# Twenty-eight small block loads moved from SyncE's queue to ScalarE's in an eight-core DeltaNet and ConvFFN kernel

## The chip, the cores and the metric

One Trainium2 chip; the program runs on eight of its cores at once, each on its own slice of the latent tokens, with no traffic between cores. The time is device microseconds of the slowest core.

## The reference, cut to what matters

Two layers over 1024 latent tokens (width 1024) with 256 context tokens. Layer 0 mixes with a bidirectional gated DeltaNet, layer 1 with multi-scale pooling, and each is followed by a ConvFFN. The DeltaNet is the part that matters here. It works on chunks: for each chunk and head a unit lower triangular matrix is solved, and a state is carried from chunk to chunk.

```python
kk = jnp.einsum('bhncd,bhnmd->bhncm', k, k)
t_mat = jnp.where(strict, beta[..., None] * kk * decay_mat, 0.0) + jnp.eye(C, dtype=jnp.float32)
...
sol = lax.linalg.triangular_solve(t_mat, rhs, left_side=True, lower=True, unit_diagonal=True)
...
def step(S, xs):
    q_c, qk_c, u_c, w_c, k_c, gl_c = xs
    v_new = u_c - jnp.einsum('bhcd,bhde->bhce', w_c, S)
    o = jnp.einsum('bhcd,bhde->bhce', q_c, S) + jnp.einsum('bhcm,bhme->bhce', qk_c, v_new)
    S = S * jnp.exp(gl_c)[..., None, None] + jnp.einsum('bhcd,bhce->bhde', k_c, v_new)
    return S, o
```

## The kernel before, in words

**Stages.** Every core does five things in a row: the modulation vectors and the norm; the projections of k and v over all tokens, and of q and z over its own window; the chain over the chunks; the output projection; two ConvFFNs with the pooling between them. The chunk is 128 tokens, and a core has 15 chunks ("units": context forward and backward, its own window forward and backward, and seven slots of the other cores' tokens). Beside the projections each unit is prepared: the matrix beta * kk * decay of all eight heads (tile `nt`) goes to a scratch in device memory (`nt_scratch`).

**The triangular inverse.** A 128x128 matrix is inverted in two steps. Its four 32x32 diagonal blocks are inverted on VectorE column by column (`inv_work`, lines L732 to L754), many blocks side by side: partition = (unit of a set, block, head), free axis = 32x32. Units come in four sets (4, 4, 4 and 3 units), and two sets at a time make a pair: tiles `blk`, `inv`, `outer` for the one, `blkb`, `invb`, `outerb` for the other. `blk_load` (line L671) brings the blocks in: for each unit of a set four DMAs of 32 KB, each 8 heads x 32 rows x 128 bytes out of `nt_scratch`. So the second pair takes 16 DMAs into `blk` and 12 into `blkb`, 28 in all. The first pair is inverted during the window projections. The second pair is inverted inside the first three units of the chain: `spare(n, place)` puts columns 0 to 9, 10 to 19 and 20 to 30 between VectorE's own steps of units 0, 1 and 2. The inverses go back to scratch, and `chain_load` reads them as diagonal blocks `E` and `ET` from the fifth unit of the chain on.

**The chain.** For each unit: ScalarE takes exp of the decay row (`eg`, L926); TensorE multiplies `LU` and `ET` (L851), ScalarE copies that to `MT` (L931); TensorE L866, VectorE `Y` (L968); TensorE L875, ScalarE `Z` (L942); TensorE L882, VectorE `UI` (L974); GpSimd makes `ke` (L813) and the decayed state `SG` (L823); TensorE L889, ScalarE `R` (L945); TensorE L904, ScalarE or VectorE `VN`; TensorE L910, and VectorE adds `SG` to give the new state (`SA`, L992). The next unit needs that state.

**What sets the order.** Each engine runs its own list in program order, and nothing passes a waiting instruction on the same engine. `meet` (line L325) is a barrier of the four computing engines; SyncE only waits for its count. SyncE issues almost every DMA; ScalarE issues only the 16 loads of the window's weights (`wqb`, L573). In VectorE's list of unit 0 stand `Y`, then `spare(0, 0)`, whose first instruction (memset of `inv`, L732) waits for all 28 block loads, then `UI`.

**SyncE's list around the change.** The two inverse stores of the first pair; the loads of units 0 and 1 (`chain_load`: one `LU` of 512 KB, four `ET` and four `E` of 32 KB, `k`, `v` and `eg` of 512 KB each); the 28 block loads; a wait for the barrier; four rows of the late modulation weights (`astc`, 512 KB each, L364); then `chain_load` of unit 2, whose `LU` and `ET` wait only for L851 of unit 0.

Of the kernel before, what the change touches and what calls it, by code (L numbers as in the profile page):

```python
# [143 lines left out]
def need(eng, sem, value):  # L144

    if value > 0:
        eng.wait_ge(sem, value)
# [24 lines left out]
def build(nc, xT, xw, small_in, const_in, c_rows, ada_c, ada_t, w_units, w_down, outT, kd, vd, gcd, ntd, gid, xd, xtd):  # L172
# [20 lines left out]
    with es:  # L193
# [129 lines left out]
        def meet(eng, n):  # L323

            eng.drain().then_inc(phase_end, 1)  # L325
            eng.wait_ge(phase_end, 4 * n)
# [25 lines left out]
        def cut_hi(act, u):  # L352
            act.wait_ge(w_loaded[u % 2], 16 * (u // 2 + 1))
            need(act, p_made, 3 * (u - 1))
            act.activation(wh[u % 2][:, :], wraw[u % 2][:, :], ACT.Copy).then_inc(w_hi, 1)  # L355
# [216 lines left out]
        def load_win(eng, i):  # L572
            eng.dma_start(wqb[i % NQB][:, :], w_units[W_CUT + i]).then_inc(wq_loaded[i % NQB], 16)  # L573
# [16 lines left out]
        def win_act(act, i):  # L590
            act.wait_ge(wq_made, i + 1)
            if i + NQB < NWU:
                load_win(act, i + NQB)
            if i == 0:
                act.wait_ge(p_conv, 2 * HEADS)
                act.wait_ge(l_done, HEADS)
            if i < HEADS:
                act.activation(qpad[:, i * WINW:(i + 1) * WINW], bank(i % 2, WINW), ACT.Copy).then_inc(wq_pad, 1)
            else:
                act.activation(z_v[:, i - HEADS, :], bank(i % 2, WN), ACT.Silu).then_inc(wq_pad, 1)  # L600
            if i == NWU - 1:
                act.wait_ge(wq_conv, HEADS)
                act.activation(q_all, q_all, ACT.Silu).then_inc(wq_silu, 1)
                act.wait_ge(wq_silu, 1)
                act.activation(qsq[:, 0:HEADS * WN], q_all, ACT.Square).then_inc(wq_sq, 1)
                act.wait_ge(wq_sum, 1)
                for j, (o, w) in enumerate(RP):
                    act.activation(qrs[:, o:o + w], bank(2 + j, w), ACT.Ln, bias=sc(C_EPS)).then_inc(wq_ln, 1)
                act.wait_ge(wq_ln, 3)
                act.activation(qrs[:, 0:HEADS * WN], qrs[:, 0:HEADS * WN], ACT.Exp, scale=-0.5).then_inc(wq_rs, 1)  # L610
# [49 lines left out]
        def blk_load(sp, s):  # L660

            if s >= 2:
                sp.wait_ge(s_["inv_turned"], s - 1)
            if s == 1:
                sp.wait_ge(p_made, 3 * W_CUT)
            for n, u in enumerate(SETS[s]):
                sp.wait_ge(nt_stored[u % 2], 16 * (u // 2 + 1))
                for b in range(NB):
                    src = ntd[u, b * BLK:(b + 1) * BLK].rearrange("i (h c) -> h i c", h=HEADS)[:, :, b * BLK:(b + 1) * BLK]
                    o = n * BLK + b * HEADS  # L670
                    sp.dma_start(inv_bufs(s)[0][o:o + HEADS, :].rearrange("p (i j) -> p i j", i=BLK), src).then_inc(blk_loaded[s], 16)  # L671
# [88 lines left out]
        def chain_load(sp, n):  # L760
            u, r = CHAIN[n], n % 2
            s, at = set_of(u)
            q = c_loaded[r]

            for t, src, x in ((ET, xtd, "mt_made"), (E, xd, "y_read")):
                sp.wait_ge(inv_stored[s], 32)
                need(sp, s_[x], 2 * nfull(n - 1))
                if t is E:
                    need(sp, s_["vn_made"], 2 * (n - 1))
                if t is ET and u not in REST_U:  # L770
                    sp.dma_start(LU[r][:, :], ntd[u]).then_inc(q, 16)
                for b in range(NB):
                    o = at * BLK + b * HEADS
                    if t is E or u not in REST_U:
                        sp.dma_start(v8(t[r])[b * BLK:(b + 1) * BLK, :, b * BLK:(b + 1) * BLK],  # L775
                                     src[s, o:o + HEADS].rearrange("h (i j) -> i h j", i=BLK)).then_inc(q, 16)
            need(sp, s_["ke_made"], n - 1)
            need(sp, s_["r_made"], 2 * (n - 1))
            need(sp, s_["qk_read"], 2 * nwin(n - 1))
            need(sp, s_["qd_made"], nwin(n - 1))  # L780
            sp.dma_start(v8(k2[r]), kd[:, :, SRC[u]:SRC[u] + P].rearrange("h p c -> p h c")).then_inc(q, 16)
            sp.dma_start(v8(vv[r]), vd[:, :, SRC[u]:SRC[u] + P].rearrange("h p c -> p h c")).then_inc(q, 16)
            sp.dma_start(eg[r][:, :], gcd[u:u + 1, :].to_broadcast([P, BW])).then_inc(q, 16)
            if u in QCOL:
                sp.dma_start(gi[r][:, :], gid[wins_before(u)]).then_inc(q, 16)
# [369 lines left out]
        def _(sp):  # L1155
# [51 lines left out]
                inv_store(sp, n)  # L1207
            for n in range(2):
                chain_load(sp, n)
            for b in range(2, 4):  # L1210
                blk_load(sp, b)
            sp.wait_ge(phase_end, 4 * 1)
            for n in range(len(CHAIN)):
                if 2 <= n + 1 < len(CHAIN):
# [59 lines left out]
        @block.scalar  # L1274
        def _(act):
            act.wait_ge(start_loaded, 64)
            act.activation(sc(C_SILU, 2 * KT), sc(C_COND, 2 * KT), ACT.Silu).then_inc(ada_silu, 1)
            for t in (srow, srowc):
                act.activation(t[:, :], t[:, :], ACT.Silu).then_inc(ada_silu, 1)
            act.activation(sc(C_ALOG, 16), sc(C_ALOG, 16), ACT.Exp)  # L1280
            for k in range(KT):
                act.wait_ge(x_loaded[k // 2], 16)
                need(act, n_sum, k - 1)
                act.activation(nsq[k % 2][:, :], xsv[:, k, :], ACT.Square).then_inc(n_sq, 1)
            cut_hi(act, 0)
            act.wait_ge(n_sum, KT)
            for i, (o, w) in enumerate(PIECES):
                act.activation(nrs[:, o:o + w], bank(i, w), ACT.Ln, bias=sc(C_EPS), scale=1.0 / D).then_inc(n_self, 1)
            act.wait_ge(n_self, 3)
            act.activation(nrs[:, :], nrs[:, :], ACT.Exp, scale=-0.5).then_inc(n_rs, 1)  # L1290
            act.wait_ge(mods_done, 1)
            for k in range(KT + 1):
                if k < KT:
                    act.wait_ge(n_tp if k % 2 else n_t, k // 2 + 1)
                    need(act, n_lo, k - 2)
                    need(act, n_win, k - 2)
                    y = ny[k % 3]
                    b = lambda who: sc(C_ME + 2 * k + who)
                    act.activation(y[:, 0:CTXW], xsv[:, k, 0:CTXW], ACT.Identity, bias=b(1), scale=sc(C_A + KT + k))
                    act.activation(y[:, CTXW:], xsv[:, k, CTXW:], ACT.Identity, bias=b(0), scale=sc(C_A + k)).then_inc(n_y, 1)  # L1300
                if k:
                    act.wait_ge(n_m, 2 * k)
                    act.activation(pxhv[:, k - 1, :], ny[(k - 1) % 3][:, :], ACT.Copy).then_inc(n_hi, 1)
                    act.activation(hinv[:, k - 1, :], ny[(k - 1) % 3][:, WIN0:], ACT.Copy).then_inc(n_win, 1)
            for v in range(NSLOT):
                if v == W_CUT - 1:
                    act.wait_ge(w_lo, W_CUT)
                    for i in range(2):
                        load_win(act, i)
                proj_act(act, v)  # L1310
                if v == W_CUT - 1:
                    for i in range(2, NQB):
                        load_win(act, i)
            for i in range(NWU):
                win_act(act, i)
                if i in EV_WIN:
                    prep_act(act, EV_WIN[i])
            meet(act, 1)
            for n in range(len(CHAIN)):
                chain_act(act, n)  # L1320
            meet(act, 2)

            for o, w in RP:
                act.activation(rrow[:, o:o + w], oT[:, o:o + w], ACT.Square).then_inc(r_sq, 1)
            for i, (o, w) in enumerate(RP):
                act.wait_ge(r_sum, i + 1)
                act.activation(rrow[:, o:o + w], bank(i, w), ACT.Ln, bias=sc(C_EPS), scale=1.0 / DK).then_inc(r_ln, 1)
            for i, (o, w) in enumerate(RP):
                act.wait_ge(r_ln, i + 1)
                act.activation(rrow[:, o:o + w], rrow[:, o:o + w], ACT.Exp, scale=-0.5).then_inc(r_rs, 1)  # L1330
            for i, f in ((0, 0), (1, None), (2, 1)):
                wnorm_act(act, i)
                if f is not None:
                    ffn_act(act, f)
# [325 lines left out]
```

## Time and profile before

| | us |
|---|---|
| median of 3 timed runs | 1225.55 |
| lowest and highest of them | 1221.7, 1243.44 |
| span of the profiled execution, slowest core (5) | 1234.9 |
| span of its fastest core (7) | 1200.8 |

The profiled execution is one execution by itself. What is recorded of it is the span from the first to the last instruction of each core; its slowest core's span stands 9.35 us above the median of the timed runs and inside their range. The rows are of core 5 unless they name another core, in us from the start of that core's span. SPq and ACTq are the stretches in which SyncE's and ScalarE's sequencers issue a DMA; "x8" is the number of instructions merged into a row.

### The profile page before, as it was taken

Reading aid. Unit: us, or ns where it says so; the run is one execution under the profiler, and the core shown is the slowest. Engines: PE = TensorE matmul, PEld = TensorE weight load, DVE = VectorE, ACT = ScalarE, POOL = GpSimd, SP = SyncE. Lnnn points to the kernel's source line nnn. Section 1 sums busy time; section 2 is a strip of 40 time slices with the busy share of each in tenths; the row PEclk is TensorE's granted clock in tenths of the full one; section 3 lists DMA queues with packets and bytes.
Section 4 is the critical chain, followed back from the end, with each engine's and each line's share of the span. In section 5 each row is a group of like instructions: output and inputs, shape, how many; then the busy total and the mean of one; then the engine's idle time right before and its main releaser. Section 6 shows DMA issues by size and latency. Waiting matters only on the chain.

```text
span 1234.9 us, 16584 instructions; the slowest of 8 cores (1200.8 to 1234.9 us)
## 1 busy us (share of the span) xinstructions
PE 972.5 (79%) x6274; PEld 898.7 (73%) x6274; DVE 750.1 (61%) x1864; ACT 405.9 (33%) x734; POOL 210.3 (17%) x134
## 2 busy tenths in 40 slices
PE   1927798999977684575578788977777999949998
PEld 0315796889867674475578788877767999949998
DVE  3375899999859977693497577865542232063320
ACT  1355135657534333224233343431132111022110
POOL 0051101012024323512121323332200000000000
PEclk9966898888878896787788899998888999979999
DMA  9804325443258587868632887775559772946834
GB/s 292 273 1 134 122 72 157 130 141 113 62 144 191 146 244 202 255 196 221 143 102 84 240 269 237 229 251 178 193 159 368 261 271 75 352 187 232 293 107 154
DMA packets 143990, 231.05 MB, mean 187 GB/s; under 512 B 51567, under 2 KB 99815, under 8 KB 141863
## 3 DMA queue, kind: packets, MB, share of 16 engines
q1 hardware_dynamic: 141607, 221.60, 57.7%
q10 hardware_dynamic: 2304, 8.39, 2.2%
q8 instruction: 50, 0.82, 0.3%
q14 instruction: 29, 0.24, 0.1%
HBM read 204.57 MB, written 25.39 MB: 186 GB/s over the span
## 4 chain that ended last, share of the span: by engine, by line
PE 44%; DVE 22%; DMA 12%; issue 8%; SPq 7%; ACT 4%; POOL 2%; DVEq 0%; ACTq 0%; POOLq 0%
PE ps L473 8%; PE ps L1088 7%; PE ps L1092 7%; PE ps L1101 7%; DVE acc L547 5%; DMA astc<-ada_t_in 4%; DMA adac<-ada_c_in 3%; DVE acc L545 2%; SPq L775 2%; PE ps L480 2%; PE ps L1515 2%; DVE astg L370 1%; SPq L671 1%; PE ps L875 1%; PE ps L904 1%
## 5 line engine op out<-in xcount | busy, mean ns | idle before, releaser
L473 PE MATMUL ps<-pxh,wh 128*128 128x446 f32 (+1 forms) x408 | 172.3, 422 | 30.3 <-DVE pxl L1382 30.3
L547 DVE SCALAR_TENSOR_TENSOR acc<-pad,small,acc 128x132 f32<-128x132 f32 (+2 forms) x576 | 193.6, 408 | 2.0
L473 PE MATMUL ps<-pxl,wh 128*128 128x446 f32 (+1 forms) x408 | 159.0, 390 | 0.0
L473 PE MATMUL ps<-pxh,wl 128*128 128x446 f32 (+1 forms) x408 | 158.9, 389 | 0.0
L473 PEld LDWEIGHTS ps<-pxh,wh 128*128 128x128 f32 x408 | 85.6, 210 | 45.1 <-issue 26.6
L1088 PE MATMUL ps<-wide,wgu 128*128 128x148 f32 (+1 forms) x704 | 94.8, 290 | 12.7 <-DVE wide L1072 12.7
L1088 PEld LDWEIGHTS ps<-wide,wgu 128*128 128x128 f32 x704 | 90.3, 197 | 13.1 <-DVE wide L1072 13.1
L718 PE MATMUL ps<-k 128*128 128x128 f32 x240 | 43.8, 357 | 71.0 <-DVE nt L708 51.9
L359 POOL TENSOR_TENSOR wl<-wraw,wh 128x1024 fp32r<-128x1024 f32 x17 | 45.2, 2658 | 312.2 <-ACT wh L355 245.0
L718 PEld LDWEIGHTS ps<-k 128*128 128x128 f32 x240 | 41.2, 265 | 74.1 <-issue 53.7
L473 PEld LDWEIGHTS ps<-pxl,wh 128*128 128x128 f32 x408 | 85.7, 210 | 10.5 <-issue 5.7
L1092 PE MATMUL ps<-wide,wgu 128*128 128x148 f32 (+1 forms) x704 | 92.8, 286 | 0.0
L473 PEld LDWEIGHTS ps<-pxh,wl 128*128 128x128 f32 x408 | 85.2, 209 | 5.6
L1092 PEld LDWEIGHTS ps<-wide,wgu 128*128 128x128 f32 x704 | 89.1, 195 | 0.0
L370 DVE CUSTOM_DVE_ANT_0 astc<-astc,srow 128x1024 f32<-128x1024 f32 x48 | 64.3, 1342 | 35.4 <-DMA astc<-ada_t_in 35.0
L1101 PE MATMUL ps<-hid,wdn 128*128 128x148 f32 (+1 forms) x704 | 84.1, 282 | 1.0 <-issue 1.0
L1101 PEld LDWEIGHTS ps<-hid,wdn 128*128 128x128 f32 x704 | 83.7, 191 | 1.4 <-issue 1.4
L1130 DVE TENSOR_SCALAR facc<-fpad,small 128x148 f32<-128x148 f32 (+1 forms) x44 | 12.9, 292 | 116.3 <-ACT fpad L1111 116.3
L699 ACT ACTIVATE decay<-decay,col_gc 128x128 f32<-128x128 f32 x120 | 36.7, 388 | 77.1 <-POOL decay L685 77.0
L685 POOL TENSOR_TENSOR decay<-gcr,const 128x1024 f32<-128x1024 f32 x15 | 45.7, 3046 | 79.8 <-DMA gcr<-gc_scratch 79.6
L708 DVE SCALAR_TENSOR_TENSOR nt<-ps,col_beta,decay 128x128 f32<-128x128 f32 x120 | 32.5, 341 | 41.0 <-ACT decay L699 30.6
L499 ACT ACTIVATE pad<-ps 128x446 f32<-128x446 f32 (+1 forms) x48 | 25.6, 534 | 94.5 <-PE ps L473 94.5
(229 smaller groups left out, 1756.3 us busy)
## 6 DMA issues: line engine op xcount, KB each, us to landing
wgu<-w_units_in SPq DMA_DIRECT2D x49, 1024.0 KB, 6.1
astc<-ada_t_in SPq DMA_DIRECT2D x48, 512.0 KB, 8.1
wdn<-w_down_in SPq DMA_DIRECT2D x16, 1408.0 KB, 11.2
astg<-ada_t_in SPq DMA_DIRECT2D x32, 512.0 KB, 5.8
k<-k_scratch SPq DMA_DIRECT2D x30, 512.0 KB, 6.3
wraw<-w_units_in SPq DMA_DIRECT2D x17, 512.0 KB, 8.0
wqb<-w_units_in ACTq DMA_DIRECT2D x16, 512.0 KB, 6.4
gcr<-gc_scratch SPq DMA_DIRECT2D x15, 512.0 KB, 10.6
```

The source lines that it names most:

```text
L359: pool.tensor_tensor(wl[u % 2][:, :], wraw[u % 2][:, :], wh[u % 2][:, :].bitcast(F32), ALU.subtract).then_inc(w_lo, 1)
L370: dve.tensor_tensor_reduce(t[:, :], t[:, :], srow[:, :], 1.0, 0.0, ALU.mult, ALU.add, sc(C_ML + n)).then_inc(a_used, 1)
L473: mm = pe.matmul(out, wt[v % 2][:, k * P:(k + 1) * P], x, start=k == 0 and n == 0, stop=k == KT - 1 and n == 2)
L499: act.activation(pad[v % 2][:, o:o + w], src, ACT.Copy).then_inc(p_read, 1)
L547: ins = dve.scalar_tensor_tensor(a[:, o:o + w], p_[:, o + j:o + j + w], wt, a[:, o:o + w], ALU.mult, ALU.add)
L685: pool.tensor_tensor(v8(G[u % 2]), v8(gcr[u % 2]), m(K_SB if u in BACK else K_SF), ALU.add).then_inc(s_["g_masked"], 1)
L699: ins = act.activation(G[u % 2][:, hs(h)], G[u % 2][:, hs(h)], ACT.Exp, bias=colu("gc", u, h))
L708: ins = dve.scalar_tensor_tensor(nt[u % 2][:, hs(h)], ps[:, 6 * HALF + h * P:6 * HALF + (h + 1) * P], colu("beta", u, h), G[u % 2][:, hs(h ...
L718: mm = pe.matmul(ps[:, 6 * HALF + h * P:6 * HALF + (h + 1) * P], k1[u % 2][:, hs(h)], k1[u % 2][:, hs(h)], start=True, stop=True)
L1088: mm = pe.matmul(bank(2 * (j % 2), gn), w[:, k * P:(k + 1) * P], wide_v[:, k, go:go + gn], start=k == 0, stop=k == KT - 1)
L1092: mm = pe.matmul(bank(2 * (j % 2) + 1, un), w[:, UNIT + k * P:UNIT + (k + 1) * P], wide_v[:, k, uo:uo + un], start=k == 0, stop=k == KT - 1)
L1101: mm = pe.matmul(bank(4 + m % 2, un), wdn[i % NDN][:, k * P:(k + 1) * P], hid_v[:, k, 0:un], start=k == 0, stop=k == FT - 1)
```

## The change

The 28 block loads of the second pair leave SyncE's list, where they stood behind the loads of units 0 and 1, and enter ScalarE's, behind the barrier that ends the projections and ahead of everything that ScalarE does in the chain. Nothing else changes; tiles, sizes, semaphores and waits are the same.

```diff
@@ sync
             for n in range(2):
                 chain_load(sp, n)
-            for b in range(2, 4):
-                blk_load(sp, b)
             sp.wait_ge(phase_end, 4 * 1)
@@ scalar
             meet(act, 1)
+            for b in range(2, 4):
+                blk_load(act, b)
             for n in range(len(CHAIN)):
                 chain_act(act, n)
```

ScalarE's list from the last activation of the window projections (`pad`, L610) to the first of the chain, before:

```order
L610 ACTIVATE pad_81<-pad_81 128x1184 [waits q_sums_read]
L926 ACTIVATE eg_128<-eg_128 128x1024 [waits c_loaded0,phase_end]
L931 ACTIVATE MT<-ps 128x512 [waits s_mt_made] x2
L937 ACTIVATE KDEC<-ps,col_kdec 128x128 [waits s_kt_made]
L937 ACTIVATE KDEC<-ps,col_kdec 128x128 x3
```

and the difference to it that the change makes:

```order
 L610 ACTIVATE pad_81<-pad_81 128x1184
+L671 DMA blk<-nt_scratch 8x32x32 x16
+L671 DMA blkb<-nt_scratch 8x32x32 x12
 L926 ACTIVATE eg_128<-eg_128 128x1024
 L931 ACTIVATE MT<-ps 128x512 x2
```

The 28 DMAs now stand between the barrier and `eg` of unit 0, with all of ScalarE's work of the chain behind them. SyncE's list, from the last two loads of unit 1 to the first load of unit 2, as difference:

```order
 L782 DMA v_127<-v_scratch 128x8x128
 L783 DMA eg_129<-gc_scratch 128x1024
-L671 DMA blk<-nt_scratch 8x32x32 x16
-L671 DMA blkb<-nt_scratch 8x32x32 x12
 L364 DMA astc_151<-ada_t_in 128x1024
 L364 DMA astc_152<-ada_t_in 128x1024
```

and what follows there now, with its waits:

```order
L364 DMA astc_154<-ada_t_in 128x1024 [waits a_used]
L771 DMA LU_122<-nt_scratch 128x1024 [waits s_mt_made,inv_stored1]
L775 DMA ET_120<-invt_scratch 32x8x32 x4
L775 DMA E_118<-inv_scratch 32x8x32 [waits s_vn_made,s_y_read,inv_stored1]
```

The four `astc` loads and the `LU` of unit 2 come up by the 28 places; `E` of unit 2 still waits for `VN` of unit 0.

## Rows read from the trace of the kernel before

**Rows 1.** The page: the chain that ended last, shares of the span by line.
```profile
PE ps L473 8%; PE ps L1088 7%; PE ps L1092 7%; PE ps L1101 7%; DVE acc L547 5%; DMA astc<-ada_t_in 4%; DMA adac<-ada_c_in 3%; DVE acc L545 2%; SPq L775 2%; PE ps L480 2%; PE ps L1515 2%; DVE astg L370 1%; SPq L671 1%; PE ps L875 1%; PE ps L904 1%
```
**Rows 2.** The chain of waits in time, 560 to 800 us: start, us, what.
```profile
578.02 0.56 SPq L671
...
597.11 5.14 DMA blkb<-nt_scratch
```
**Rows 3.** Timeline, chain start to state of unit 0: start, us, engine line, [idle before].
```profile
576.96 1.06 ACT L926 ACTIVATE eg<-eg 128x1024 f32<-128x1024 f32 x1 [1.49 <-DVEq L325]
580.40 3.51 PE L851 MATMUL ps<-ET,LU 128*128 128x128 f32 x16 [9.02 <-POOL LU L810]
582.48 0.60 ACT L931 ACTIVATE MT<-ps 128x512 f32<-128x512 f32 x1 [4.47 <-PE ps L851]
585.78 1.51 DVE L968 TENSOR_TENSOR Y<-E,ps 128x512 f32<-128x512 f32 x2 [8.89 <-PE ps L866]
592.86 0.60 ACT L945 ACTIVATE R<-ps 128x512 f32<-128x512 f32 x1 [2.98 <-PE ps L889]
602.69 0.91 DVE L732 MEMSET inv<- 128x1024 f32 x1 [15.40 <-DMA blkb<-nt_scratch]
607.17 1.27 DVE L974 TENSOR_TENSOR UI<-Y,ps 128x512 f32<-128x512 f32 x2
607.99 3.37 PE L904 MATMUL ps<-R,UI 128*128 128x128 f32 x16 [14.28 <-DVE UI L974]
612.52 0.69 DVE L992 TENSOR_TENSOR SA<-ps,SG 128x512 f32<-128x512 f32 x1 [2.32 <-issue]
```
**Rows 4.** Timeline, the end of unit 1, the same three steps.
```profile
630.82 0.60 ACT L945 ACTIVATE R<-ps 128x512 f32<-128x512 f32 x1 [3.71 <-PE ps L889]
631.51 2.01 PE L904 MATMUL ps<-R,UI 128*128 128x128 f32 x16
635.11 0.69 DVE L992 TENSOR_TENSOR SA<-ps,SG 128x512 f32<-128x512 f32 x1 [1.82 <-issue]
```
**Rows 5.** SyncE's queue, block loads of the second pair, and what follows.
```profile
578.02 7.22 SPq L671 DMA_DIRECT2D blk<-nt_scratch  x7
585.90 4.35 SPq L671 DMA_DIRECT2D blk<-nt_scratch  x8
590.36 7.24 SPq L671 DMA_DIRECT2D blkb<-nt_scratch  x12
597.70 1.82 SPq L364 DMA_DIRECT2D astc<-ada_t_in  x4
```
**Rows 6.** SyncE's queue, block loads of the first pair's second set.
```profile
466.22 13.72 SPq L671 DMA_DIRECT2D blkb<-nt_scratch  x8
479.99 4.34 SPq L671 DMA_DIRECT2D blkb<-nt_scratch  x8
```
**Rows 7.** ScalarE's queue at that time: first and last of four 512 KB loads.
```profile
467.69 0.33 ACTq L573 DMA_DIRECT2D wqb<-w_units_in  x1
...
469.06 2.82 ACTq L573 DMA_DIRECT2D wqb<-w_units_in  x1
```
**Rows 8.** Windows: length, five engines' busy us (x), PEclk, DMA share, GB/s.
```profile
576.00:578.00 2.00, 0.00 (x0) 0.00 (x0) 0.89 (x1) 1.04 (x1) 1.02 (x2) 0.50 0.74 138
578.00:582.00 4.00, 1.60 (x7) 1.63 (x8) 0.00 (x0) 0.01 (x1) 3.70 (x6) 0.50 1.03 316
582.00:584.00 2.00, 2.00 (x14) 2.00 (x13) 0.00 (x0) 0.65 (x2) 2.00 (x2) 0.62 0.50 86
590.00:598.00 8.00, 3.71 (x34) 3.52 (x32) 0.00 (x0) 1.19 (x2) 0.00 (x0) 0.95 0.34 53
```
**Rows 9.** Core 2's first-pair and core 4's second-pair block loads on SyncE's queue.
```profile
453.88 17.90 SPq L671 DMA_DIRECT2D blkb<-nt_scratch  x16
...
584.45 4.74 SPq L671 DMA_DIRECT2D blkb<-nt_scratch  x12
```
**Rows 10.** Line L775, the 112 other 32 KB loads: issue to landing.
```profile
DMA to landing us min/median/max: 1.7/3.9/9.8
```

## The prediction

> **What bounds the kernel now.** I began with the chain that ended last, as the page sums it up. No line owns it: the largest has 8%, and the line of the block loads, L671, has 1% [rows 1]. So the most that moving these loads could ever give is the stretch in which that line stands. The chain of waits in order of time shows it: from 578.02 us it is made of nothing but SyncE issuing block loads, 28 loads up to 597.60, then the landing of the last one for 5.14 us [rows 2], and then VectorE's memset of `inv` at 602.69 [rows 3]. The timeline of that stretch shows who is held up. VectorE has done `Y` of unit 0 at 587.29 (585.78 + 1.51) and then sits idle for 15.40 us on the block loads; `UI`, which TensorE needs for L904, stands behind in its list and comes at 607.17; `R`, the other input of L904, was there from 592.86 on [rows 3]. So the block loads are on the path, by their issue: the chain of unit 0 waits for them. After that VectorE's columns of the inversion, the stores of the inverses and the later loads follow one another, so I take it that what unit 0 gains or loses is passed to the end.
>
> **The change part by part.** The edits have one answer between them: when does the new state of unit 0 (`SA`, 612.52 before) come?
>
> *What is removed.* SyncE's 19.58 us of issue (578.02 to 597.60: 7 loads in 7.22, 8 in 4.35, one at about 590, 12 in 7.24) [rows 5]. With it goes VectorE's wait of 15.40 us in its present form.
>
> *What is added.* ScalarE issues the same 28 DMAs. They begin when the barrier opens, where `eg` began: 576.96, so only 1.06 us earlier than on SyncE [rows 3, 5]. Call their issue time X. ScalarE's first activation of the chain, `eg`, stands behind them and starts at 576.96 + X. It used to run during SyncE's issue; now the two are in series. That cover is what the change gives up.
>
> *From `eg` to the state.* `eg` takes 1.06, and `MT` follows at once, since L851 needs nothing of ScalarE and is done by 583.9 [rows 3]. From `MT` to the start of `R` it was 592.86 - 582.48 = 10.38 with nothing in between that waited on the block loads [rows 3]. From `R` to the state I take unit 1, where VectorE was in time: 635.11 - 630.82 = 4.29 [rows 4]. Together 15.73 us. Unit 0 before cannot be used for the last piece, as TensorE had stood idle for 14.28 us there and L904 took 3.37 us for 16 matmuls instead of 2.01 [rows 3, 4]. The cold start does not vanish: TensorE will now idle between L851 and L866, at the granted 0.50 at which such a stretch begins (the 1.2 GHz level), and L851 shows the price, 3.51 us for 16 [rows 3, 8]. But L866 no longer queues behind the second half of L851, which ran on until 583.91 while `MT` had its first half by 583.08. I set the two against each other and count nothing; the bounds are -0.8 (583.91 - 583.08) and +1.5 (3.51 - 2.01).
>
> *The inversion's first columns.* `Y` ends 4.81 after `MT` (587.29 - 582.48), so at 5.87 after X. The last landing comes about 0.53 (its own issue) before X ends plus 5.14, that is 4.6 after X: VectorE's wait for DMA is gone or nearly so. The memsets and four columns take 607.17 - 602.69 = 4.48, so `UI` comes 10.35 after X, and `R` at 11.44 is the later one [rows 3]. The inversion is hidden behind `R` as long as the last landing comes within 6.5 us after X. Other 32 KB loads took between 1.7 and 9.8 us to land [rows 10]; at 9.8 the path would be 2.8 us longer. I take zero.
>
> *What SyncE now does instead.* Its four `astc` loads move from 597.70 to about 578, and `LU` of unit 2 follows as soon as L851 of unit 0 is done, about 584 [rows 3, 5]. Nobody waits for them so early, so this gives nothing. But it puts 4 x 0.524 + 0.524 = 2.6 MB beside the block loads. Before, the block loads had only the tail of the loads of unit 1 beside them: 138 x 2 + 316 x 4 + 86 x 2 = 1.71 MB in 576 to 584, of which some 0.25 MB was their own [rows 8].
>
> *The sum.* New state at 576.96 + X + 15.73; old state at 612.52. Difference = X - 19.83 us. The whole prediction is X.
>
> *X.* The trace has no such load on ScalarE's queue; its 512 KB loads there took 0.33 us to issue when alone and 2.82 for the fourth of a burst [rows 7], so the queue can be held up as SyncE's is. From both sides, then: below, core 4's 12 loads in 4.74, a pitch of 0.395, hence X = 11.1 and -8.8 us [rows 9]. Above, core 2's 16 in 17.90, a pitch of 1.12, hence X = 31.3 and +11.5 us [rows 9]. That upper row is the nearest case I have. In the first pair the block loads were on one queue while the other carried four 512 KB loads, and on core 5 eight of them took 13.72 us, a pitch of 1.72; once those loads were through, eight took 4.34, a pitch of 0.54 [rows 6, 7]. The change makes the same picture with the queues exchanged. The large traffic is now 1.46 + 2.6 = 4.1 MB, which at 316 GB/s keeps the DMA engines full for 12.9 us [rows 8]. At a pitch of 1.72 they let 7.5 block loads through, and the other 20.5 take 11.1: X = 24.0. At the pitch of 1.03 that the second pair saw beside large loads (7 in 7.22) [rows 5], 12.5 get through and 15.5 take 8.4: X = 21.3. I take the middle, X = 22.6, hence +2.8 us.
>
> The Trainium skill speaks against the change too. "DMA: Bandwidth & Descriptors", section "Issuing engines are not separate DMA queues", says that DMAs of the sync and scalar engines run on the same 16 DMA engines and interleave, and that a second issuer saves only sequencer time. With the sharing that it describes the sum is the one above; without any it would be 28 x 0.54 = 15.1 and -4.7 us, which is the first rival.
>
> **Time.** The profiled span of 1234.9 becomes 1237.7. That execution stands 9.35 above the median of the timed runs, and I carry the difference over: 1225.55 + 2.8 = 1228.3 us.
>
> **The rivals.**
> *Faster: ScalarE's queue is free of the large loads.* The block loads no longer stand behind `k`, `v` and `eg` of unit 1 in one queue. If their queue of their own lets them through at the pitch of the quiet stretches, 0.54, X is 15.1 and the time 1220.8; at core 4's pitch 1216.7. For it: the DMA share was 0.34 in 590 to 598, so in quiet the issue and not the transfer set the pace [rows 8]. Against it: rows 6. The skill's "Perfetto Trace Analysis", section "DMA Optimizations", says that balancing issues over engines may help where descriptor generation is the bottleneck; the trace agrees that issue binds in 585 to 598, but here the second issuer has work waiting behind.
> *Slower: the burst lasts.* If the 512 KB loads and the block loads slow one another so that the pitch stays near 1.12 to the end, ScalarE reaches `eg` only at 608 and the state comes 11.5 us late: 1237.1. It decides from a pitch of 0.71 on (19.83 / 28); for a loss over 7 us it must be 0.96. For it: rows 6 and 9. Against it: SyncE's large loads are finite, five and no more until unit 0 is through.
> *No effect: SyncE's release pays it back.* If SyncE, free 19.6 us earlier, brought something that unit 1 or 2 waits for, the loss would be hidden and the time 1225.5. Against it: `E` of unit 2 waits for `VN` of unit 0, wherever SyncE stands.
>
> **How the numbers follow.** Forecast (X from 19.8 to 27, 0 to +7 us): 0.50. Faster rival: 0.25. Slower rival: 0.20. No effect: 0.05. The range goes from the lower bound of X, 1216.7, to a little above the upper, 1237.1, for the landing and the cold start: 1217 to 1239. The likeliest case's own range is 1225.5 to 1233. About 2%, 24.5 us, is what a measurement of this kernel can tell from no change. A loss of that size needs X = 44, a pitch of 1.58 throughout: 0.02. A gain of that size is above the whole wait of 15.40 and landing together: 0.01. Within 2%: 0.97.
>
> **What would show each step.** In the profile after: 28 issues of L671 on ACTq from the barrier on, and their length X, about 22.6, with a slow first third beside `astc` and a pitch near 0.54 at the end; `eg` of unit 0 right behind them; VectorE's wait ahead of the memset of `inv` then ends with `Y` or at most 2 us later, not with SyncE; L904 of unit 0 waits for `R` and not for `UI`; the state 15.7 us after `eg` starts. The forecast is wrong if X is under 19.8, if the last landing comes more than 6.5 us after X ends, or if the shift of unit 0 is not found again where the inversion ends, two units later.

## The result, and the profile after

| | before | after |
|---|---|---|
| median of 18 runs, us | 1225.06 | 1234.8 |
| ratio to before, 95% interval | | 1.0084 (1.0059 to 1.0109) |
| span of the profiled execution, slowest core | 1234.9 (core 5) | 1229.2 (core 7) |

The change costs 0.84%, 10.3 us (7.2 to 13.4). The ratio leaves out executions in a slower state that any kernel can fall into, in which some cores run at a lower granted clock (four of the 18 before took 1282 to 1296 us), so it is not exactly the quotient of the two medians. The two spans say nothing of that: which core is the slowest, and by how much, differs from one execution to the next by more than the effect. So the comparison goes by a length within a core: from the end of the last activation of the projections (`pad`, L610) to the start of the new state of unit 0 (`SA`, L992). I call it D. Before, its mean over the eight cores was 35.5 us (31.4 to 40.0); after, it is 47.1 (44.5 to 50.0), 11.6 us more.

The timeline of the changed kernel on its slowest core 7, ScalarE and its queue first, then what hangs on it, answers to [rows 3 and 5] (start, us, what, [idle before <- releaser]):

```profile
557.32 1.19 ACT L610 ACTIVATE pad<-pad 128x1184 f32<-128x1184 f32 x1
560.00 24.01 ACTq L671 DMA_DIRECT2D blk<-nt_scratch  x16
584.10 6.35 ACTq L671 DMA_DIRECT2D blkb<-nt_scratch  x12
590.50 1.06 ACT L926 ACTIVATE eg<-eg 128x1024 f32<-128x1024 f32 x1 [31.99 <-issue]
...
592.09 3.78 PE L866 MATMUL ps<-E,MT 128*128 128x128 f32 x16 [23.82 <-ACT MT L931]
594.28 0.69 DVE L968 TENSOR_TENSOR Y<-E,ps 128x512 f32<-128x512 f32 x1 [34.34 <-PE ps L866]
...
595.91 0.69 DVE L968 TENSOR_TENSOR Y<-E,ps 128x512 f32<-128x512 f32 x1 [0.95 <-PE ps L866]
596.76 0.91 DVE L732 MEMSET inv<- 128x1024 f32 x1 [0.16 <-issue]
601.60 1.53 DVE L974 TENSOR_TENSOR UI<-Y,ps 128x512 f32<-128x512 f32 x2 [0.28 <-DVE invb L748]
603.33 0.60 ACT L945 ACTIVATE R<-ps 128x512 f32<-128x512 f32 x1 [2.98 <-PE ps L889]
604.02 2.01 PE L904 MATMUL ps<-R,UI 128*128 128x128 f32 x16
...
607.62 0.69 DVE L992 TENSOR_TENSOR SA<-ps,SG 128x512 f32<-128x512 f32 x1 [2.74 <-issue]
```

The issue runs from 560.00 to 590.45: X is 30.45 us here, 29.4 on the mean of the cores (26.7 to 32.5), where SyncE had taken 19.58 on core 5 [rows 5] and 17.5 on the mean. `eg` follows it at once. VectorE no longer waits for a DMA ahead of `inv` (0.16 us, before 15.40 [rows 3]): it waits 34.34 us for L866 instead, whose result `Y` needs. L904 starts right behind the first `R`. `SA` comes 17.12 after `eg`, 16.2 on the mean.

Nine of the 28 single issues, the 7th to the 15th, as pieces of the chain of waits of the same core (gaps of some 0.03 us between them left out):

```profile
564.99 0.60 ACTq L671
565.62 0.96 ACTq L671
566.62 3.62 ACTq L671
570.27 4.08 ACTq L671
574.38 4.65 ACTq L671
579.06 0.60 ACTq L671
579.70 2.69 ACTq L671
582.42 0.51 ACTq L671
582.96 0.51 ACTq L671
```

The 13 issues that start ahead of 582.42 take 22.42 us, a pitch of 1.72; the other 15 take 8.03, a pitch of 0.54. Both are the pitches of [rows 6]. SyncE's queue at that time, and the windows (length, busy us of five engines, granted clock, DMA share, GB/s), show with what the burst shares the DMA engines; they answer to [rows 5 and 8]:

```profile
562.12 1.01 SPq L781 DMA_DIRECT2D k<-k_scratch  x1
563.18 1.51 SPq L782 DMA_DIRECT2D v<-v_scratch  x1
564.73 3.40 SPq L783 DMA_DIRECT2D eg<-gc_scratch  x1
568.23 1.96 SPq L364 DMA_DIRECT2D astc<-ada_t_in  x4
570.29 0.39 SPq L771 DMA_DIRECT2D LU<-nt_scratch  x1
570.72 5.25 SPq L775 DMA_DIRECT2D ET<-invt_scratch  x4
```

```profile
560.00:566.00 6.00, 2.56 (x12) 2.59 (x13) 0.00 (x0) 0.00 (x0) 3.05 (x6) 0.50 1.22 231
566.00:572.00 6.00, 2.27 (x14) 2.03 (x13) 0.00 (x0) 0.00 (x0) 0.00 (x0) 0.78 1.08 227
572.00:578.00 6.00, 0.00 (x0) 0.00 (x0) 0.00 (x0) 0.00 (x0) 0.00 (x0) 0.50 1.04 374
578.00:584.00 6.00, 0.00 (x0) 0.00 (x0) 0.00 (x0) 0.00 (x0) 0.00 (x0) 0.50 0.54 126
```

From 560 to 584 us 5.75 MB were moved (958 x 6 us), of which 0.5 MB is the burst, with the DMA share over 1 until 578. `k`, `v` and `eg` of unit 1 are issued after the barrier here, not before it.

### The profile page after: what moved, and what is told of

Its sections match the earlier page's. It is cut to its first block, busy times and chain, and to the rows that moved or that the text cites. A ratio compares the mean times of both kernels' runs of the same rounds, so it can differ in the third digit from the quotient of the medians.

```text
span 1229.2 us, 16583 instructions; the slowest of 8 cores (1199.9 to 1229.2 us)
## 1 busy us (share of the span) xinstructions
PE 955.1 (78%) x6274; PEld 879.9 (72%) x6274; DVE 749.2 (61%) x1864; ACT 405.3 (33%) x734; POOL 209.9 (17%) x134
## 4 chain that ended last, share of the span: by engine, by line
PE 39%; DVE 28%; DMA 11%; issue 8%; ACT 5%; SPq 5%; ACTq 3%; POOL 1%; DVEq 0%; POOLq 0%
DVE acc L547 10%; PE ps L1088 7%; PE ps L1092 7%; PE ps L1101 7%; DMA astc<-ada_t_in 5%; DVE acc L545 3%; DMA adac<-ada_c_in 3%; DVE astg L370 3%; ACTq L671 2%; PE ps L473 2%; PE ps L904 2%; PE ps L582 2%; PE ps L1515 2%; DVE nt L708 1%; PE ps L861 1%
## 5 line engine op out<-in xcount | busy, mean ns | idle before, releaser
L547 DVE SCALAR_TENSOR_TENSOR acc<-pad,small,acc 128x132 f32<-128x132 f32 (+2 forms) x576 | 196.3, 414 | 2.0
L473 PE MATMUL ps<-pxh,wh 128*128 128x446 f32 (+1 forms) x408 | 165.7, 406 | 30.3 <-DVE pxl L1382 30.3
L473 PE MATMUL ps<-pxl,wh 128*128 128x446 f32 (+1 forms) x408 | 153.2, 375 | 0.0
L473 PE MATMUL ps<-pxh,wl 128*128 128x446 f32 (+1 forms) x408 | 152.7, 374 | 0.0
L473 PEld LDWEIGHTS ps<-pxh,wh 128*128 128x128 f32 x408 | 80.1, 196 | 45.0 <-issue 25.1
L1088 PEld LDWEIGHTS ps<-wide,wgu 128*128 128x128 f32 x704 | 90.3, 197 | 13.1 <-DVE wide L1072 13.1
L473 PEld LDWEIGHTS ps<-pxl,wh 128*128 128x128 f32 x408 | 80.4, 197 | 10.5 <-issue 4.8
L473 PEld LDWEIGHTS ps<-pxh,wl 128*128 128x128 f32 x408 | 80.1, 196 | 6.8
L1130 DVE TENSOR_SCALAR facc<-fpad,small 128x148 f32<-128x148 f32 (+1 forms) x44 | 12.9, 292 | 116.0 <-ACT fpad L1111 116.0
L813 POOL TENSOR_TENSOR ke<-k,eg 128x1024 f32<-128x1024 f32 x15 | 37.0, 2464 | 122.6 <-ACT eg L926 122.5
```

Of the source, the lines that this page charges most:

```text
L473: mm = pe.matmul(out, wt[v % 2][:, k * P:(k + 1) * P], x, start=k == 0 and n == 0, stop=k == KT - 1 and n == 2)
L547: ins = dve.scalar_tensor_tensor(a[:, o:o + w], p_[:, o + j:o + j + w], wt, a[:, o:o + w], ALU.mult, ALU.add)
L813: pool.tensor_tensor(ke[r][:, :], k2[r][:, :], eg[r][:, :], ALU.mult).then_inc(s_["ke_made"], 1)
L1088: mm = pe.matmul(bank(2 * (j % 2), gn), w[:, k * P:(k + 1) * P], wide_v[:, k, go:go + gn], start=k == 0, stop=k == KT - 1)
```

## The experiments

Three theories stood against each other. A: what counts is how long the burst keeps `eg` of unit 0 waiting on ScalarE, and that is set by the large loads beside it. B: ScalarE's queue is slow with such a burst by itself. C: the loss sits elsewhere in the chain.

Each kernel was timed beside the kernel before on the same chip; only the ratio is read. There were three rounds, the first two on one chip and the third on another: with the first four kernels the kernel before took 1228 us, with the next four 1258, with the last four 1253, at a mean granted clock of 0.90, 0.86 and 0.86. D before comes from one profile at 0.90 and was not taken again in the later rounds; D of the changed kernel was 47.1 at 0.90 and 46.8 at 0.86 in the third round, so this kernel's D hardly changed with the clock.

**Taking the large loads away from beside the burst.**

```diff
# e1_hold_astc, on the changed kernel; e2_quiet has these waits between chain_load(0) and chain_load(1)
+                if n == 0:
+                    for s in (2, 3):
+                        sp.wait_ge(blk_loaded[s], 16 * NB * len(SETS[s]))
                 for b in range(LATE0 if n == 0 ...
                     late_load(sp, b)
```

> The changed kernel, but SyncE waits for the landing of all 28 block loads before it issues the four astc loads (and with them LU and ET of unit 2). Theory A (the issue on ScalarE's queue is stretched because 512 KB loads of SyncE's queue share the DMA engines): 2.6 MB of the large traffic goes, about 10 us of it at the 250 GB/s seen, so the issue time X falls from about 30 us to 20 to 23 us and the time from 1234.8 to about 1226. Theory B (ScalarE's queue is by itself slow with such a burst): X stays at 28 to 32 us and the time at 1235. Theory C (the loss sits somewhere else in the chain): X falls but the time stays.

> The changed kernel, but SyncE issues only the loads of unit 0, then waits for the landing of all 28 block loads, and only then issues the loads of unit 1 and astc: ScalarE's burst meets no large load of SyncE's except the tail of unit 0's. Theory A: X is 15 to 17 us (28 at the quiet pitch of 0.54), eg of unit 0 about 14 us earlier than in the changed kernel; unit 1's loads are issued about 20 us after the barrier and may give 1 to 4 us back; the time is 1220 to 1225. Theory B: X 28 to 32, the time 1235 or more.

Core 7 of e1_hold_astc, then core 7 of e2_quiet, ScalarE's queue:

```profile
560.37 15.87 ACTq L671 DMA_DIRECT2D blk<-nt_scratch  x16
576.34 6.35 ACTq L671 DMA_DIRECT2D blkb<-nt_scratch  x12
582.74 1.06 ACT L926 ACTIVATE eg<-eg 128x1024 f32<-128x1024 f32 x1 [23.86 <-issue]
```

```profile
558.52 9.11 ACTq L671 DMA_DIRECT2D blk<-nt_scratch  x16
567.73 6.36 ACTq L671 DMA_DIRECT2D blkb<-nt_scratch  x12
574.13 1.06 ACT L926 ACTIVATE eg<-eg 128x1024 f32<-128x1024 f32 x1 [17.10 <-issue]
...
592.88 1.06 ACT L926 ACTIVATE eg<-eg 128x1024 f32<-128x1024 f32 x1 [2.74 <-DMA eg<-gc_scratch]
```

Mean X over the cores: 29.4 in the change, 20.1 without `astc` and unit 2's `LU` beside it, 14.4 without unit 1's loads either. The last 12 loads take the same time in all three (5.9, 6.2 and 6.0 us on the mean); only the first 16 change: 23.4, 13.7, 8.2. Theory B falls: left alone, ScalarE's queue issues the burst at a pitch of 0.51, no slower than SyncE's did. Theory C falls too, as the time follows X: ratio 0.9998 (0.9964 to 1.0032), then 0.9943 (0.9901 to 0.9985). In the second, unit 1's `eg` waits 2.74 us for its own load, so a part is given back.

**Another place on SyncE's queue, and no loads at all.**

```diff
# e3_between, on the kernel before (SyncE)
-            for n in range(2):
-                chain_load(sp, n)
+            chain_load(sp, 0)
             for b in range(2, 4):
                 blk_load(sp, b)
+            chain_load(sp, 1)
# e4_no_blocks: the two lines of blk_load left out, and VectorE's wait for them
```

> The kernel before, but SyncE issues the 28 block loads between the loads of unit 0 and those of unit 1. Theory A: ScalarE stays free and the burst is off the path by some 10 us earlier start, so VectorE's wait of 15.4 us shrinks to about 5 us or less, and unit 1's loads (needed some 30 us after the barrier) still come in time: the time falls by 8 to 10 us to about 1216. Rival D (unit 1's loads take the place of the block loads in VectorE's or TensorE's wait): the time stays at 1225 or rises.

> The kernel before without the 28 block loads and without the wait for them: VectorE inverts what lies in the tiles, so the second pair's inverses are those of other data; every other instruction stays. The ceiling of any better place for the loads. If the wait of 15.4 us is the whole cost of them, the state of unit 0 comes 15 us earlier and the time falls to about 1210. If less than 10 us comes out at the end, something later takes the gain back, and the loss of the change must be explained by more than the issue time.

e3_between, core 5 (SyncE's queue, then VectorE):

```profile
553.63 11.69 SPq L671 DMA_DIRECT2D blk<-nt_scratch  x16
565.42 7.07 SPq L671 DMA_DIRECT2D blkb<-nt_scratch  x12
...
576.23 0.91 DVE L732 MEMSET inv<- 128x1024 f32 x1 [3.74 <-DMA blkb<-nt_scratch]
```

The ratio is 0.9913 (0.988 to 0.9947); once more on another chip, 0.9884 (0.9846 to 0.9922):

> The order unit 0, 28 block loads, unit 1 once more, on one chip with its two neighbours: a ratio of 0.988 to 0.994 to the kernel before.

The ceiling, with no block loads, is 0.9871 (0.9824 to 0.9919), and its D is 22.4. The wait for the burst was worth 13.1 us of D (35.5 - 22.4), and the end of the program got all of it: 15.8 us (9.9 to 21.6).

**Further forward on SyncE's queue.** e5_first issues all 28 ahead of unit 0's loads, e6_straddle 16, e9_eight_first 8; the rest stands between units 0 and 1.

```diff
# e9_eight_first (blk_load got a slice of the set's units)
+            blk_load(sp, 2, slice(0, 2))
             chain_load(sp, 0)
+            blk_load(sp, 2, slice(2, 4))
+            blk_load(sp, 3)
             chain_load(sp, 1)
```

> The kernel before, but SyncE issues all 28 block loads first and the loads of units 0 and 1 behind them. Theory A (what counts is what stands behind the burst on its queue and how much of the burst lies ahead of the barrier): the blocks are in before VectorE asks, but the loads of unit 0, needed at the barrier, now come 15 to 20 us later, so TensorE and ScalarE wait for them; the state of unit 0 comes no earlier than with the burst between units 0 and 1 (25.4 us after the last activation of the projections on average) and probably 3 to 8 us later: 1217 to 1223. If the loads of unit 0 had 15 us to spare, it would be as good as the ceiling, 1210.

> The kernel before, but in the order: 16 block loads, unit 0, 12 block loads, unit 1. Theory A: unit 0's loads come some 9 us later than before; they had about 6 to 9 us to spare, so unit 0 starts 0 to 3 us late, and the last block lands earlier than with all 28 between units 0 and 1, where VectorE still waited 1.6 to 5.9 us: 1211 to 1217, as good as that order or slightly better.

> The order 16 block loads, unit 0, 12 block loads, unit 1 once more: a ratio of 0.986 to 0.992. If the state of unit 0 decides (25.3 against 25.4 us after the last activation of the projections on average), it is equal to the order with all 28 between.

> SyncE in the order: 8 block loads, unit 0, 20 block loads, unit 1. With all 28 between, VectorE still waited 1.6 to 5.9 us for the last block; with 16 first, that wait was gone but eg of unit 0 started 4 to 9 us after the last activation of the projections, in place of 1.5. Theory A: 8 first takes 4 to 5 us of issue out of the wait and delays unit 0's loads by as much, which most cores have to spare: the state of unit 0 comes 23 to 25 us after the last activation of the projections, ratio to the kernel before 0.987 to 0.992, at or slightly under both neighbours.

Core 3 of e5_first, then core 3 of e9_eight_first:

```profile
542.79 12.33 SPq L671 DMA_DIRECT2D blk<-nt_scratch  x16
555.22 7.26 SPq L671 DMA_DIRECT2D blkb<-nt_scratch  x12
...
577.17 1.06 ACT L926 ACTIVATE eg<-eg 128x1024 f32<-128x1024 f32 x1 [15.66 <-DMA eg<-gc_scratch]
```

```profile
545.06 8.09 SPq L671 DMA_DIRECT2D blk<-nt_scratch  x8
553.19 0.47 SPq L771 DMA_DIRECT2D LU<-nt_scratch  x1
...
568.17 1.06 ACT L926 ACTIVATE eg<-eg 128x1024 f32<-128x1024 f32 x1 [1.49 <-DVEq L325]
...
579.05 0.91 DVE L732 MEMSET inv<- 128x1024 f32 x1 [0.16 <-issue]
```

With all 28 first the wait moves to ScalarE, which now waits for unit 0's loads: D 30.3, ratio 0.996 (0.993 to 0.9989). With 16 first VectorE waits for nothing, but `eg` starts 2.4 to 9.4 us after `pad` in place of 1.5: 0.9888 (0.986 to 0.9917), again 0.9886 (0.9842 to 0.993). With 8 first neither engine waits for more than 2 us: D 22.4, the same as without any loads, ratio 0.9876 (0.9808 to 0.9944). The 8 are nearly free, as SyncE sat idle there in the kernel before, between its last store of an inverse and the `LU` of unit 0:

```profile
553.88 0.98 SPq L677 DMA_DIRECT2D invt_scratch<-invtb  x1
558.89 0.32 SPq L771 DMA_DIRECT2D LU<-nt_scratch  x1
```

The intervals of these orders overlap; that 8 first is the best of them is D's word, not the clock's.

**Part of the burst on ScalarE, and the burst ahead of the barrier.**

```diff
# e7_split: e3_between with the 12 loads of blkb on ScalarE
             meet(act, 1)
+            blk_load(act, 3)
# e8_act_early: the changed kernel, the loads in ScalarE's last step of the projections
# and no longer behind meet
             if i == NWU - 1:
+                for b in range(2, 4):
+                    blk_load(act, b)
                 act.wait_ge(wq_conv, HEADS)
```

> 16 block loads on SyncE between units 0 and 1, the other 12 on ScalarE behind the barrier as in the change. Theory A: ScalarE's work of the chain waits for 12 issues beside the large loads of unit 1 and astc: 12 to 18 us, so eg of unit 0 starts that much late and the state comes 28 to 34 us after the last activation of the projections, against 25.4 with all on SyncE and 47 in the change: time 1219 to 1225. If only the number of loads on ScalarE mattered (12/28 of the changed kernel's loss over the better order, 20 us), it would be 1223.

> The changed kernel with the 28 block loads on ScalarE's queue ahead of its last steps of the projections (silu, square, norm of q), some 14 us before the barrier, where ScalarE is idle for about 6 us in all. Theory A: the burst, 20 to 30 us beside the loads of units 0 and 1, is still in series with ScalarE's work, less the idle time that it fills: barrier and chain come 15 to 20 us late, VectorE's wait of 15 us is gone: the time is 1225 to 1232, a few us under the changed kernel. If ScalarE's queue position ahead of the barrier were free, it would be 1212.

e7_split: the 12 loads take 11.2 us on the mean, D is 30.6, the ratio 0.9976 (0.9939 to 1.0012), against 0.9913 and 0.9884 with the same 12 on SyncE. As expected of A, and again a loss against its neighbour. VectorE still waited 1.0 to 9.6 us for the last block on every core, and on core 1, where D is 40.6 (29.2 on the mean of the others), that block took longer to land than any row above had shown:

```profile
573.71 16.35 DMA blkb<-nt_scratch
```

e8_act_early came out worse than either theory's number: 1.0133 (1.0092 to 1.0174), 16.7 us of 1258. Core 4:

```profile
556.63 0.29 ACT L600 ACTIVATE zq<-ps 128x148 f32<-128x148 f32 x1 [1.82 <-PE ps L582]
556.69 21.29 ACTq L673 DMA_DIRECT2D blk<-nt_scratch  x16
578.07 4.85 ACTq L673 DMA_DIRECT2D blkb<-nt_scratch  x12
582.97 1.19 ACT L605 ACTIVATE zq<-zq 128x1184 f32<-128x1184 f32 x1 [26.05 <-issue]
...
592.35 1.19 ACT L612 ACTIVATE pad<-pad 128x1184 f32<-128x1184 f32 x1
```

I had set ScalarE's idle time there against the burst, but that idle time lies behind `zq`, in waits on steps that cannot begin before it, so it hides nearly nothing. From the last `zq` of L600 to the end of `pad` it is 36.91 us here (593.54 - 556.63) and 39.9 on the mean of the cores; in the kernel before, where no burst lies between, the mean is 11.5. So the barrier comes 28.3 us late. D falls from 35.5 to 22.6. The sum, +15.4, is near the measured 16.7.

**The change once more.**

> The changed kernel once more beside them. Theory A: the state of unit 0 comes 9 to 13 us later than before and the time is 1.006 to 1.011 of it; the profile shows 16 issues on ScalarE's queue in 20 to 26 us and 12 in 5 to 7.

Ratio 1.0084 (1.0043 to 1.0125), D 46.8, the 16 in 22.9 us and the 12 in 5.7 on the mean.

All of it beside D (us, mean over eight cores; before 35.5):

| kernel | burst | D, less before's | ratio |
|---|---|---|---|
| changed; again | ScalarE, behind the barrier | +11.6; +11.3 | 1.0084; 1.0084 |
| e1_hold_astc | the same, `astc` held | +2.5 | 0.9998 |
| e2_quiet | the same, unit 1 and `astc` held | -2.8 | 0.9943 |
| e7_split | 16 SyncE, 12 ScalarE | -4.9 | 0.9976 |
| e5_first | SyncE, ahead of unit 0 | -5.2 | 0.996 |
| e3_between; again | SyncE, between | -10.1; -12.3 | 0.9913; 0.9884 |
| e6_straddle; again | SyncE, 16 first | -10.2; -11.5 | 0.9888; 0.9886 |
| e9_eight_first | SyncE, 8 first | -13.1 | 0.9876 |
| e4_no_blocks | none | -13.1 | 0.9871 |
| e8_act_early | ScalarE, ahead of the barrier | -12.9, barrier +28.3 | 1.0133 |

Turned into us by the time before, every interval but one holds the D of its kernel (for e8_act_early the sum); e6_straddle's begins at -10.4 us where its D is -10.2. That e2_quiet gained 7.0 us where its D says 2.8 lies within its interval (1.8 to 12.2) and was not followed up.

## Why the prediction was right or wrong, step by step

**Where the path lies: right.** The burst was on the path by its issue, and what unit 0 lost was found where the inversion ends and at the end: from `pad` to the first store of the second pair's inverses it was 89.6 us before and 100.9 after, on the mean of the cores, 11.3 more.

**Series instead of cover: right.** `eg` stands behind the issue in every profile, and e1, e2 and e7 show the time to go with it.

**From `eg` to the state, 15.73 us: 16.2 on the mean.** The missing 0.5 is the cold start that I had set against an earlier L866 and counted at nothing: on core 7 L866 took 3.78 us at a granted clock of 0.50 (the 1.2 GHz level), after TensorE had been idle for 23.82, where it took 1.95 on core 5 before; it began 0.63 us after `MT` and not 2.14, and that gave most of it back. 0.5 lies inside the bounds that I gave it.

**VectorE's wait and the landing: right.** The memset follows `Y` in all of the change's cores. That 9.8 us bounds a landing was not right: in e7_split one took 16.35.

**What SyncE does instead: right in kind.** Its earlier loads bring unit 1 next to nothing (from state to state 21.4 us, before 21.8, on the mean), and they slow the burst: holding `astc` and `LU` back gives 9.3 us of X (29.4 - 20.1).

**X, the term that was mis-sized.** I put 22.6 and it was 29.4; by "X - 19.83" that is +9.6, close to the 10.3 measured. The quiet pitch in it, 0.54, was right for half of the cores (see the last section). Wrong was the length of the crowded stretch, from the first issue to the end of the last slow one (over 0.65 us): I had 4.1 MB at 316 GB/s, 12.9 us, and the eight cores show 17.0 to 24.4, mean 20.9. Only 9 to 13 block loads got through in it, a pitch of 1.72 on core 7 and 1.87 to 2.15 on the others. The windows of that stretch on cores 5 and 3:

```profile
556.45:575.28 18.83, 4.29 (x24) 4.08 (x24) 0.00 (x0) 0.00 (x0) 3.05 (x6) 0.59 0.88 245
559.53:583.89 24.36, 4.73 (x24) 4.52 (x24) 0.00 (x0) 0.00 (x0) 3.05 (x6) 0.57 0.81 207
```

The amount was the small part of the miss. The cores moved 4.8 MB on the mean in that stretch (GB/s times length), some 0.36 of it the burst's own, so 4.4 MB stood beside the burst where I had 4.1. The rate was the large part: 206 to 252 GB/s, mean 230, where I had taken 316 from a window of 4 us. As an estimate, 4.4 MB at 316 GB/s would have taken 14 us. Why the rate is lower over the whole stretch is not shown.

Core 7 is the one with most traffic, 5.2 MB beside the burst. I had taken what is left at the barrier from core 5 of the kernel before, where SyncE issued its last load of unit 1 by 577.92, 0.96 us after the barrier opened; on core 7 of the changed kernel that was at 568.13, 8.1 us after it. With its 22.4 us in place of 12.9, my own sum gives 22.4 + 15 x 0.54 = 30.5, where 30.45 was measured. I had also taken a mean with a pitch of 1.03, which nothing supports now.

**The 19.83, too, was core 5's.** That core had one of the longest waits before: its D was 37.1, the mean 35.5. On the mean the change breaks even at X = 17.8 (35.5 - 1.5 from `pad` to the barrier - 16.2), and 29.4 - 17.8 is the 11.6 us by which D grew.

**The forecast and its rival.** The forecast of +2.8 us was a quarter of the loss; its own case had X up to 27 and the time up to 1233, and both were exceeded. The time, 1234.8, is within the wide range only because that covered the rivals too, and it is nearest to the slower rival's 1237.1. That rival had the price right (a mean pitch of 29.4 / 28 = 1.05) and the course wrong: the pitch did not stay near 1.12, on core 7 it was 1.72 and then 0.54. The rule of the Trainium skill that DMAs of both issuers interleave on the same engines ("DMA: Bandwidth & Descriptors", section "Issuing engines are not separate DMA queues") is borne out by e1 and e2, where X falls from 29.4 to 20.1 and 14.4 as SyncE's large loads go. The same section of the Trainium skill calls the sequencer time usually small beside the DMA itself; here it was 29.4 us for 28 loads, and it counted in full because computation stood behind it.

## What to carry to other kernels

Before moving a burst of small DMAs to another queue, ask what computation stands behind it there: on a queue that only issues, its time can be hidden, on a computing engine it is in series. Size the burst by the traffic that will lie beside it at its new moment, on several cores and not on one, since a burst issued beside large loads can take twice the time of a quiet one; and take the rate from a stretch of such mixed traffic, not from a peak window. And look first for a better place on the old queue: here 8 loads fitted into an idle gap and the other 20 ahead of loads that nobody needed yet, which took off all that the burst had cost.

## What the runs showed that was not expected

An issue of a 32 KB load can take 4.65 us beside large loads of another queue (574.38 above), against 0.51 in quiet, and on core 2 of the same execution:

```profile
566.43 8.61 ACTq L671
```

Two queues did not shield the small transfers from the large ones. The quiet pitch goes by the core: the last 12 loads took 4.9 to 5.0 us on cores 0, 2 and 4 of the changed kernel (most single issues 0.38) and 6.35 on cores 1, 3, 5 and 7 (0.51), and in e12_changed_again 4.9 on cores 0, 4 and 6 and again 6.35 on the four odd ones. So the 0.395 of core 4 that the prediction took as a lower bound was the quiet pitch of that core, not of core 5. And ScalarE's issue time is free only where the engine idles for something that does not depend on it: on the mean 29 us of it ahead of `zq`'s activation delayed the barrier by 28.3.
